# A norm bound found on the chip picks between all key blocks and the near ones, in a differential-attention decoder block

### Which function is being tuned?

```python
def alibi_slopes(n_heads):
    return jnp.asarray([2.0 ** (-8.0 * (i + 1) / n_heads) for i in range(n_heads)], dtype=jnp.float32)
...
s = jnp.einsum('bhmqd,bhmkd->bhmqk', qblk, kt).astype(jnp.float32) * scale
dist = (qpos[:, None] - kpos[None, :]).astype(jnp.float32)        # (Qb, S)
s = s - slopes[:, None, None, None] * dist                         # ALiBi on both maps
s = jnp.where(kpos[None, :] <= qpos[:, None], s, -jnp.inf)
p = jax.nn.softmax(s, axis=-1)                                     # (B, H, 2, Qb, S)
a = p[:, :, 0] - lam * p[:, :, 1]                                  # differential map
return jnp.einsum('bhqk,bhke->bhqe', a.astype(vt.dtype), vt)       # (B, H, Qb, 2d)
```

### What was edited?

The program is recorded twice, with `skip` true and false, by the same code; the two recordings agree up to a fork before the fifth group, and share that part. The heads go in the order 2, 3, 0, 1, so all key blocks that the two ways treat differently come after the fork. Before it, GpSimd squares the keys and queries of heads 0 and 1, TensorE sums the squares over the 64 channels of each map by matmuls with a column of ones, and VectorE reduces them to the largest squared key norm and the largest squared query norm. A flag says whether their product, with 1% added to each factor, is below 24,000. Every engine waits for the flag, loads it into a register and jumps to one of the two recordings of the rest. With `skip`, a query block takes only key blocks whose nearest distance times the slope is at most 144. Units of one, two or three query blocks arise so, and a unit of three is joined with one of one. The share of the filling work is reckoned anew: up to the fork against the units there plus 60, behind it against the units left.

The diff without its re-indentation, cut to its core:

```diff
+ZERO_AT = 104.0 + 40.0
+NORM_BOUND = 24000.0
...
+    def mark(self, flag):
+
+        self.parting = {e: len(self.ops[e]) for e in ENGS}
+        self.flag = flag
+        flag.needs_inc = True
...
+def run_both(nc, fast, general, choice):
+
+    fast.match(general)
+    general.sems = fast.sems
+    fast.finalize()
+    general.finalize()
+
+    def play(name, e):
+        waited = {}
+        fast.replay(name, e, 0, waited)
+        sem, value = fast.flag.token
+        if waited.get(sem, 0) < value:
+            e.wait_ge(fast.sems[sem], value)
+            waited[sem] = value
+        r = e.alloc_register("way_" + name)
+        e.reg_load(r, choice)
+        with e.If_lt(r, 1):
+            arm(general, name, e, dict(waited))
+        with e.If_cmp(r, 1, "IS_GE"):
+            arm(fast, name, e, dict(waited))
...
+    def arm(prog, name, e, waited):
+        prog.replay(name, e, 1, waited)
+        if name == "sp":
+            for o in prog.final_ops:
+                e.wait_ge(prog.sems[o.token[0]], o.token[1])
...
+            p.op("dve", lambda e: e.memset(sel, 0.0), writes=[("sel",)])
+            for m in range(2):
+                p.op("dve", (lambda e, m=m: e.memset(sel[64 * m:64 * m + 64, m:m + 1], 1.0)), reads=[("sel",)], writes=[("sel", m)])
...
+                    if not kq_left:
+                        square(0)
+                        square(1)
...
+            HEADS = [2, 3, 0, 1]
...
-                kq.sort(key=lambda x: (x[3], x[0] != "q"))
-                while kq[0][3] == 0:
+                    kq.sort(key=lambda x: (HEADS.index(x[3]), x[0] != "q"))
+                    while kq[0][3] == HEADS[0]:
...
+            NORMS = [("k", 0, 0), ("k", 0, 1), ("k", 1, 0), ("k", 1, 1), ("q", 0, 0), ("q", 1, 0)]
+            sq = [reg(gc_off + 8 * K + i * 4 * K, 4 * K, BF16) for i in range(2)]
+            way = []
+
+            def square(i):
+                if i >= len(NORMS):
+                    return
+                what, h, kd = NORMS[i]
+                src = KT[h][:, kd * 2048:(kd + 1) * 2048] if what == "k" else QT[h]
+                names = [("KT", h, kd, t) if what == "k" else ("QT", h, t) for t in range(4)]
+                p.op("pool", (lambda e: e.tensor_tensor(out=sq[i % 2], in0=src, in1=src, op=ALU.mult)), reads=names, writes=[("sq", i % 2)])
+
+            def norm_tile(i):
+                def mm(bk):
+                    def make(k):
+                        def f():
+                            p.op("pe", (lambda e: e.matmul(bank(bk)[:, 2 * k:2 * k + 2], lhsT=sq[i % 2][:, k * 128:(k + 1) * 128], rhs=sel,
+                                                           start=(k == 0), stop=True, skip_group_check=True)),
+                                 reads=[("sq", i % 2), ("sel", 0), ("sel", 1)], writes=[("bank", bk)])
+                        return f
+                    return [make(k) for k in range(16)]
+
+                def post(bk):
+                    p.op("dve", (lambda e: e.tensor_reduce(out=S_NM[:, i:i + 1], in_=bank(bk)[:, 0:32], axis=mybir.AxisListType.X, op=ALU.max)),
+                         reads=[("bank", bk)], writes=[("nm", i)])
+                    dve_took(0.2, True)
+                    square(i + 2)
+                    if i == len(NORMS) - 1:
+                        for a, lo, hi in ((0, 0, 4), (1, 4, 6)):
+                            p.op("dve", (lambda e, a=a, lo=lo, hi=hi: e.tensor_reduce(out=S_KQ[:, a:a + 1], in_=S_NM[:, lo:hi],
+                                                                                     axis=mybir.AxisListType.X, op=ALU.max)),
+                                 reads=[("nm", x) for x in range(lo, hi)], writes=[("kqm", a)])
+                        p.op("dve", (lambda e: e.tensor_scalar(out=nmb, in0=S_KQ, scalar1=1.01, scalar2=None, op0=ALU.mult)),
+                             reads=[("kqm", 0), ("kqm", 1)], writes=[("nmb",)])
+                        T["dve"] += 0.6
+                return {"mm": mm, "post": post, "n": 16, "w": 0.057}
+
+            def way_tile():
+                def mm(bk):
+                    def make(a):
+                        def f():
+                            p.op("pe", (lambda e: e.matmul(bank(bk)[0:1, a * 128:(a + 1) * 128], lhsT=nmb[:, a:a + 1], rhs=identb,
+                                                           start=(a == 0), stop=True, skip_group_check=True)),
+                                 reads=[("nmb",), ("identb",)], writes=[("bank", bk)])
+                        return f
+                    return [make(a) for a in range(2)]
+
+                def post(bk):
+                    p.op("dve", (lambda e: e.tensor_reduce(out=S_ROW, in_=bank(bk)[0:1, 0:256].rearrange("p (a k) -> p a k", a=2),
+                                                           axis=mybir.AxisListType.X, op=ALU.max)),
+                         reads=[("bank", bk)], writes=[("row",)])
+                    p.op("dve", (lambda e: e.tensor_tensor(out=S_PROD, in0=S_ROW[:, 0:1], in1=S_ROW[:, 1:2], op=ALU.mult)),
+                         reads=[("row",)], writes=[("prodn",)])
+                    way.append(p.op("dve", (lambda e: e.tensor_scalar(out=S_WAY, in0=S_PROD, scalar1=NORM_BOUND, scalar2=None, op0=ALU.is_lt)),
+                                    reads=[("prodn",)], writes=[("way",)]))
+                    dve_took(0.6, True)
+                return {"mm": mm, "post": post, "n": 2, "w": 0.057}
...
-        GROUPS = [(s, h) for one, two in ((3, 0), (2, 1)) for h in range(4) for s in (one, two)]
+            GROUPS = [(s, h) for one, two in ((3, 0), (2, 1)) for h in HEADS for s in (one, two)]
...
+            for i in range(len(NORMS)):
+                fill.q.insert(2 + 4 * i, norm_tile(i))
+            fill.q.insert(2 + 4 * len(NORMS), way_tile())
...
+                def near(j):
+
+                    if not skip:
+                        return 4
+                    return sum(1 for qb in range(4) if SLOPES[h] * (256.0 * (4 * s + qb - j) - 255.0) <= ZERO_AT)
+
+                def full(j, w, place=0):
+                    return [(j, [(qb, place + qb) for qb in range(w)], False)]
...
+                    js = {w: [j for j in range(4 * s) if near(j) == w] for w in range(5)}
+                    fu = [full(j, 2) for j in js[2]] + [full(j, 4) for j in js[4]]
+                    if js[1] and js[3]:
+                        fu.insert(0, full(js[3][0], 3) + full(js[1][0], 1, 3))
+                    else:
+                        fu = [full(j, w) for w in (1, 3) for j in js[w]] + fu
+                    edge = max(1, len(fu) // 4)
+                    cut = [0, edge, len(fu) // 2, len(fu) - edge, len(fu)]
                 gu = []
                 for k in range(4):
-                    gu += [full(j) for j in range(k * s, (k + 1) * s)] + ds[k:k + 1]
+                        gu += fu[cut[k]:cut[k + 1]] + ds[k:k + 1]
...
+            FORK = [k for k in range(NU) if units[k][:2] == GROUPS[4]][0]
+            rest_work = sum(work[:FORK]) + 60.0
...
+                if n + 1 == FORK:
+                    while not way:
+                        T["pe"] += fill.step()[0]
+                    run_hot()
+                    p.mark(way[0])
+                    rest_work = sum(work[n + 1:])
...
+        progs = [Prog(nc, st), Prog(nc, st)]
+        flag = [emission(p, skip) for p, skip in zip(progs, (True, False))][0]
+        run_both(nc, *progs, flag.bitcast(mybir.dt.int32))
```

More of the change, by code:

```diff
@@ L51, in __init__, with match @@
         self.alias = {}
+        self.parting = None
+        self.flag = None
+    def mark(self, flag):
+        self.parting = {e: len(self.ops[e]) for e in ENGS}
+        self.flag = flag
+        flag.needs_inc = True
+    def match(self, other):
+        for e in ENGS:
+            assert self.parting[e] == other.parting[e], e
+            for x, y in zip(self.ops[e][:self.parting[e]], other.ops[e][:self.parting[e]]):
+                assert x.dma == y.dma and [(d.eng, d.idx) for d in x.waits] == [(d.eng, d.idx) for d in y.waits], (e, x.idx)
+                x.needs_inc = y.needs_inc = x.needs_inc or y.needs_inc
     def place(self, name, off, nbytes):
@@ L137, in finalize, with replay @@
         for n in names:
[L138 to L142, removed]
+            if n not in self.sems:
+                self.sems[n] = self.stack.enter_context(self.nc.semaphore("s_" + n))
+    def replay(self, eng_name, engine, part, waited):
+        cut = self.parting[eng_name]
+        for o in self.ops[eng_name][:cut] if part == 0 else self.ops[eng_name][cut:]:
             need = {}
@@ L156, in replay, with _ @@
                 ins.then_inc(self.sems[o.token[0]], 16 if o.dma is not None else 1)
[L158 to L181, removed]
+def run_both(nc, fast, general, choice):
[21 more added lines that the diff above has]
+                e.wait_ge(prog.sems[o.token[0]], o.token[1])
+    with nc.Block() as block:
+        @block.sync
+        def _(e):
+            play("sp", e)
+        @block.scalar
+        def _(e):
```

(164 more changed lines are left out.)

1800 lines of the change are left out of this document (848 added, 952 removed).

### What did one profiled run look like?

One profiled execution on the slowest core, in us unless ns is written; L12 is line 12 of the kernel. 1 busy time (PEld: TensorE's weight loads), 2 busy tenths in 40 slices (PEclk: granted clock), 3 DMA queues, 4 the chain that ended last, 5 costly groups with the idle time before them and its releaser, 6 DMA issues.

```text
span 813.8 us, 16049 instructions; the slowest of 8 cores (806.6 to 813.8 us)
## 1 busy us (share of the span) xinstructions
PE 749.7 (92%) x5661; PEld 401.4 (49%) x5740; DVE 362.1 (44%) x814; ACT 426.0 (52%) x640; POOL 126.2 (16%) x141
## 2 busy tenths in 40 slices
PE   4899999999998998998899899998799999999996
PEld 1454444455655555555555565555344444444442
DVE  3666454223645455355455555545622222222344
ACT  3446454367776776666667677766122222222443
POOL 1100000100000010010000101000233333332564
PEclk9999999999999999999999999999999999999999
DMA  8958973900000010010100001000472222220487
GB/s 207 225 162 215 226 168 59 161 2 2 2 2 14 15 27 2 2 27 2 27 1 2 15 14 28 1 2 14 78 175 37 36 40 39 39 39 1 175 292 257
DMA packets 39680, 57.66 MB, mean 71 GB/s; under 512 B 23825, under 2 KB 24209, under 8 KB 39346
## 3 DMA queue, kind: packets, MB, share of 16 engines
q1 hardware_dynamic: 31682, 39.58, 17.0%
q0 software_dynamic: 7776, 16.78, 13.2%
q10 hardware_dynamic: 144, 0.26, 0.1%
HBM read 59.76 MB, written 8.39 MB: 84 GB/s over the span
## 4 chain that ended last, share of the span: by engine, by line
PE 78%; DVE 8%; issue 6%; ACT 5%; DMA 2%; POOL 1%; DVEq 0%; ACTq 0%; POOLq 0%
PE psum L1290 13%; PE psum L1033 12%; PE psum L751 11%; PE psum L653 10%; PE psum L973 8%; PE psum L639 7%; PE psum L1343 7%; PE psum L1297 7%; ACT arena L1002 4%; PE psum L796 2%; DMA arena<-w_wide 2%; DVE arena L1083 1%; POOL arena L1093 1%; DVE arena L1102 1%; DVE arena L1069 1%
## 5 line engine op out<-in xcount | busy, mean ns | idle before, releaser
L1002 ACT ACTIVATE arena<-psum 128x1024 bf16<-128x1024 f32 (+1 forms) x348 | 268.8, 838 | 105.3 <-PE psum L973 104.6
L1033 PE MATMUL psum<-arena 128*128 128x130 bf16 x2176 | 160.3, 223 | 11.9 <-DVE arena L1014 7.2
L1033 PEld LDWEIGHTS psum<-arena 128*128 128x128 bf16 x2176 | 128.2, 99 | 71.2 <-issue 64.5
L751 PE MATMUL psum<-arena 128*128 128x512 bf16 x470 | 116.6, 379 | 4.4 <-DVE arena L1056 1.4
L1290 PE MATMUL psum<-arena 128*128 128x512 bf16 x504 | 117.5, 385 | 2.4 <-DVE arena L888 2.0
L1302 ACT ACTIVATE arena<-psum,arena 128x512 f32<-128x512 f32 x64 | 44.0, 687 | 127.7 <-PE psum L1290 127.7
L973 PE MATMUL psum<-arena 64*128 64x512 bf16 (+3 forms) x640 | 89.7, 350 | 18.5 <-ACT arena L1002 17.4
L1306 DVE SCALAR_TENSOR_TENSOR arena<-arena,psum 128x512 f32<-128x512 f32 x64 | 43.8, 688 | 117.6 <-PE psum L1297 117.6
L653 PE MATMUL psum<-arena 128*128 128x512 bf16 x374 | 87.3, 379 | 0.4
L1290 PEld LDWEIGHTS psum<-arena 128*128 128x128 bf16 x512 | 50.6, 99 | 64.2 <-issue 5.4
L639 PE MATMUL psum<-arena 128*128 128x512 bf16 x249 | 65.0, 402 | 6.7 <-DVE arena L571 3.9
(11 more groups left out here) (87 smaller groups left out, 578.5 us busy)
## 6 DMA issues: line engine op xcount, KB each, us to landing
arena<-x_perm SPq DMA_DIRECT2D x48, 512.0 KB, 5.7
arena<-w_chunk POOLq DMA_DIRECT2D x40, 256.0 KB, 4.8
out_own<-arena SPq DMA_DIRECT2D x15, 512.0 KB, 4.6
arena<-w_y POOLq DMA_DIRECT2D x8, 256.0 KB, 5.8
arena<-wo_r POOLq DMA_DIRECT2D x1, 2048.0 KB, 19.1
arena<-w_wide POOLq DMA_DIRECT2D x4, 256.0 KB, 10.6
arena<-w_wide POOLq DMA_DIRECT2D x1, 1024.0 KB, 12.9
arena<-gpost SPq DMA_DIRECT2D x1, 512.0 KB, 14.0
```

The source lines that it names most:

```text
L751: p.op("pe", (lambda e: e.matmul(bank(bk), lhsT=lhs(kc), rhs=rhs(kc), start=(kc == 0), stop=(kc == n - 1))), reads=rd, writes=[("bank", bk)])
L1002: p.op("act", (lambda e, a0=a0, a1=a1, c0=c0, c1=c1, bias=bias: e.activation(out=PT[sl][:, a0:a1, c0 * 128:c1 * 128], in_=psum[:, a0:a1, c ...
L1033: p.op("pe", (lambda e, kd=kd, m=m, cb=cb, acc=acc, first=first, vj=vj: e.matmul(acc, lhsT=PT[sl][:, 2 * kd + m, cb * 128:(cb + 1) * 128], ...
```

### What were the times without the change?

| What | Value |
|---|---|
| Median of 3 executions | 813.27 us (813.0 to 865.99) |
| The profiled execution | 815.35 us, its span 813.8 us on core 6 |
| Spans of the 8 cores | 806.6 to 813.8 us |
| TensorE matmul busy | 749.7 us, 92% of the span |
| ScalarE busy | 426.0 us, 52% |
| VectorE busy | 362.1 us, 44% |
| GpSimd busy | 126.2 us, 16% |
| Chain that ended last | TensorE 78%, VectorE 8%, issue 6%, ScalarE 5% |

### What was expected?

TensorE was taken as the limit of the attention stretch, busy 90.3 of 100 us. The sum was 813.3 - 41.3 (cut) + 9.7 (small matmuls) + 5.7 (jump) + 3 (waiting power) = 790 us, 8 times in 10 between 779 and 803.

### Did it help?

The edit cost 5.5% of the run time.

| Kernel | Median | Beside the kernel before |
|---|---|---|
| before | 813.5 us (814.9 and 813.7 in the two series of experiments) | |
| changed | 857.8 us (856.7 to 859.5, 4 executions) | ratio 1.0551, 95% interval 1.0522 to 1.0579 |

The change made the kernel 44 us slower; 790 us was forecast. The cut itself was made: 1,780 value matmuls in place of 2,176, and ScalarE busy 377.9 us in place of 426.0.

The account below looks back on a forecast made before the run.

Parts of the forecast that it names:

- a test and a fork: Costs added to the cut kernel: 9.7 us for small matmuls, 5.7 for waiting and jumping, 3 for a waiting power.
- 99 query columns less are 41.3 us of TensorE: Attention, heads 0 and 1: 99 of 544 query columns drop out, 24.75 full units at 1.67 us, 41.3 us.
- I take it as time: Attention: all 41.3 us of TensorE shorten the kernel, since projections can move into what ScalarE still needs.
- the milder bad case: Attention: shortened groups of three to five units leave TensorE waiting for each group's end on VectorE; half the gain, about 803 us.
- The jump: At the fork: every engine waits for the flag and jumps; 5.7 us, one transfer's landing, for code from memory.
- The squares: Norm test: six GpSimd squares, 5.1 us each, on an engine busy 8 of 100 us; a waiting power perhaps 3 us.
- The small matmuls: Norm test on TensorE: 98 small matmuls, each with a weight load of 99 ns, add 9.7 us.
- The strongest way named to the slower side: At the flag: the norm bound fails and only the costs stay, 832 us; given little chance.

### Why was the prediction wrong?

The kernel went from 813.5 to 857.8 us, where 790 was forecast; beside the 814.9 us of the kernel before in the first series of experiments the loss is 42.9 us, and that is split here. The main cause is TensorE's granted clock in the merge, a stage that the change does not touch and for which the prediction's sum has no term: 0.81 of full speed for 161 us. It cost about 30 us, as two comparisons show. With 24 useless matmuls in the two waits at the start of the merge the clock stayed at 1.00 and the same kernel took 827.2 us, 30.6 less. And in the three executions of the changed kernel in which only half of the cores had the lower clock, those ended on average 31 us after the others. The rest, some 12 us, is a cut that brought 15.5 us instead of 41.3, against a test and a fork that cost 27.8 instead of 18.4.

| Step | Kernel run | us | Difference |
|---|---|---|---|
| before | | 814.9 | |
| key blocks left out, no test, no fork | the cut alone | 799.4 | -15.5 |
| test and fork, flag there before the fork | norm tiles earlier in the queue | 814.4 | +15.0 |
| tiles forced before the fork | the change, merge's start kept busy | 827.2 | +12.8 |
| clock of the merge at 0.81 | the change (measured in a series of its own) | 857.8 | +30.6 |

- **"99 query columns less are 41.3 us of TensorE" was right.** With the key blocks left out and no test or fork the value and score matmuls' busy time fell from 250.0 to 208.8 us, by 41.2.
- **"I take it as time" failed.** The prediction counted the whole of that as time; the kernel without test and fork took 799.4 us, only 15.5 less than before. Between the ends of the first and the last group TensorE's busy time fell by 31.1 us (less than 41.2, as neighbouring records overlap and some of the kernel before are missing), but its idle time rose from some 30 to 53.6 us and the stretch shortened by only 11.0. Most of the rise is the wait of the value matmuls for the mask, 26.2 us in place of 7.2. Head 0's groups now have three to five units, and in its four groups TensorE idles 18.2 of 63.1 us. A group's end (the mask stands behind the gating on VectorE, and that behind the power on GpSimd) is, by this reading, no longer hidden by other units. The prediction named this as the milder bad case, at 803 us, 13 us above its forecast; it took 25.8 us of the 41.3. (Half of the 41.3 gone would by its own terms have been 811 us; 803 is about half of the net gain.)
- **The jump was sized well, the fork was not.** For waiting and jumping 5.7 us were put down, the landing time of a transfer; with the flag in time ScalarE had 6.6 us between two exponentials, 1.28 of them the load of its table. That code has to come from memory fits the traffic in that time, which is that of the instruction queues alone (7 packets); that the size agrees is partly luck, as no row priced a jump. What the sum left out is that the flag might not be there. It was still behind other tiles in the queue, so tiles were forced through one PSUM bank, much of the time at half clock, and ScalarE had no exponential from 270.0 to 303.9 us. With the test's tiles moved forward, so that none were forced, the kernel took 814.4 us: by the table the forcing cost 12.8 us.
- **The squares were put on an "idle" engine for 3 us.** GpSimd was idle, but its six squares hold up VectorE (rows below): VectorE's busy time rose from 363.3 us without test and fork to 382.8, by 19.5. Some 2 us of it are the test's own instructions on VectorE; the rest lies in instructions that did not change, held by six squares of 3.6 us. What this cost in time is not told apart; it is within the 15.0 us of the test and the fork. The small matmuls went the other way: 16 take 0.54 us, so some 3 us in all instead of 9.7.
- **The merge was not in the sum at all.** The prediction put nothing down for it, as if a stage with the same work must take the same time. What lowered its clock is shown only this far. The traced cores keep 1.00 when the waits at the merge's start are filled (827.2 us), when the stretch at the fork is filled with useless matmuls (831.6 us), and when no tiles are forced (814.4 us); the kernel with test and fork but all key blocks has the slow stretch and no wait at the merge, and stays at 1.00; the kernel before has the waits and no slow stretch, and stays at 1.00. So the lower clock went with the two together: a stretch of 30 us with a mean clock of 0.62 at the fork, and two waits of 2.6 us at the merge, 300 us later. That both are needed, or are enough, is not shown. In three of four executions of the changed kernel half of the cores kept their clock, and in one of ten of the kernel with the flag in time two cores ended some 30 us late with a mean clock as low. The changed kernel was measured once, in a series for which the record names no chip, and not again beside the others (on chips 13 and 6); what the chip, or the order in which the cores reach the merge, has to do with it was not tested. A stretch of forced tiles without the test did not come out as slow (0.88) and so did not tell. Why the clock falls stays open.

The strongest way named to the slower side, that the norm bound would fail and all key blocks be computed, did not happen: the kernel ran the recording that leaves blocks out (1,780 value matmuls).

### What carries over to other kernels?

A cut in the work of the busiest engine is worth its busy time only where something else can fill it: count what remains in each group against the latency of the group's end. A flag that all engines wait for belongs well ahead of its fork, in the queue as it is executed and not only in the list. And after any change that adds idle time, read the granted clock of every stage, the untouched ones too.

### What was not expected of the hardware?

**GpSimd's squares hold up VectorE.** In the timeline of the changed kernel, start and length, engine and line:

```profile
177.83 7.33 POOL L898 TENSOR_TENSOR arena<-arena 128x2048 bf16<-128x2048 bf16 x2 [25.64 <-PE psum L710]
...
179.18 2.52 DVE L1151 TENSOR_TENSOR arena<-arena 128x512 bf16<-128x512 bf16 x1 [0.71 <-ACT arena L1139]
181.66 0.69 DVE L871 SCALAR_TENSOR_TENSOR arena<-arena,psum 128x512 f32<-128x512 f32 x1
182.45 3.25 DVE L880 TENSOR_TENSOR arena<-arena 128x512 f32<-128x512 f32 x1
...
203.78 3.60 POOL L898 TENSOR_TENSOR arena<-arena 128x2048 bf16<-128x2048 bf16 x1 [1.02 <-PE psum L904]
...
204.17 3.23 DVE L1198 SCALAR_TENSOR_TENSOR arena<-arena 128x4 f32<-128x4 f32 x1
```

L898 are the squares. L1198 works on four columns and takes 0.22 us in the kernel without squares; here it ends with the square, after 3.23. L1151, a mask that takes 0.42 us in that kernel, and L880, an addition that takes 0.68 there, end within 0.6 us of a square's end. L871, one of whose inputs is in PSUM, takes its usual 0.69 us in the midst of one. The Trainium skill ("SBUF — State Buffer", section "SBUF: two separate sides") says that the two engines share a pair of SBUF ports, and that an instruction of VectorE with two SBUF inputs and one of GpSimd that reads SBUF exclude each other for the whole instruction. The trace agrees on all four.

**A clock of 0.81 on pairs of cores.** In one execution of the changed kernel cores 0, 1, 4 and 5 ended at 824.7, 828.6, 826.2 and 828.3 us with mean clocks of 0.959 to 0.967, the other four at 853.1 to 856.6 us with 0.924 to 0.931: it came by pairs of cores. In another cores 0, 1, 4 and 5 had it and the others not, in a third all of one die and none of the other. In the profiled execution all eight had it, from about 607 to 769 us. The Trainium skill ("TensorE: Matmul & The Clock Gate", section "Seeing it yourself") tells of a current limit of 13/16 of the clock that takes a whole die once three of its cores run dense matmuls, and that holds while the load lasts. The level agrees (0.81); the rest does not. By that rule the kernel before would lose some 30 us in its merge as well (an estimate, 154 us at 0.81), and there eight cores ran dense at 1.00 for 154 us. In the changed kernel it ended in the midst of the dense merge, and in two of four executions it left half of each die alone.

**The table of ScalarE is loaded anew behind the jump**, in 1.28 us just before the first exponential, both with the forced tiles and without. The kernel with the key blocks left out and no jump has no such load there.
